# Write-backs of the late weight slabs placed later, and the second group's first loads placed behind the first group's last down slab

### What does this kernel compute?

```
h = rms_norm(x, g1);  proj = h @ w_in               # x: (16, 2048, 1024), w_in: 1024 x 2560
lru_x, lru_gate, q, k, v = split(proj)
out_a = gelu(lru_gate) * rg_lru(conv4(lru_x))       # width 512
out_b = rms_norm((softmax1 - lam * softmax2) @ v)   # 4 heads, block-causal mask
x = x + concat(out_a, out_b) @ w_out                # 1024 x 1024
h = rms_norm(x, g2);  gate, val = split(h @ w_up)   # 1024 x 6144
x = x + (gelu(conv3(gate)) * val) @ w_down          # 3072 x 1024
out = rms_norm(x, gf)
```

### Which lines change?

Two things are changed in the plan, and none in the computation. A write-back of a late slab is looked at as if it were ready 6 us later than its data is. The plain loads of the second group's first three pairs of up slabs, and the loads of x for the second group's output projection, are not placed before the planned end of the first group's last down slab load (`last_dn[0]` is overwritten at each slab, so it holds the last one when the second group is listed).

```diff
+LAG = {"wb2": 6.0}
...
+        n.lag = LAG.get(tag, 0.0)
...
                 for n in av:
-                    t = n.ready + slack.get(e, 0.0)
+                    t = n.ready + slack.get(e, 0.0) + n.lag
...
                         node({"sp": 0.1}, lambda e: e.dma_start(out=wsl_d[si], in_=ap()), reads=bufs + ([b_early] if early else []) + list(more),
-                             writes=[b_slabd[si]], dma=524288, pri=pri, tag="wb")
+                             writes=[b_slabd[si]], dma=524288, pri=pri, tag="wb2" if late else "wb")
...
                 n = node({"sp": 0.1}, lambda e: e.dma_start(out=ap(), in_=wsl_d[si]), reads=[b_slabd[si]] + ([b_gate] if early else []),
-                         writes=bufs, dma=524288, pri=pri, tag="ld", soft=fifo)
+                         writes=bufs, dma=524288, pri=pri, tag="ld", soft=fifo,
+                         behind=[last_dn[0]] if now[0] == 1 and key[0] == "up" and key[1] < 3 else [])
...
-                v = load_x(x_d, gi, t, xr, P_xr, behind=behind)
+                v = load_x(x_d, gi, t, xr, P_xr, behind=list(behind) + ([last_dn[0]] if gi == 1 else []))
...
+        last_dn = {}
...
                     sl = [load_slab(("dn", c2 * 3 + ks, hf), P_F, ringF_, pr) for hf in range(2)]
+                    last_dn[gi] = sl[1].ld
```

More of the change, by code:

```diff
@@ L91 @@
     __slots__ = ("i", "alts", "fn", "reads", "writes", "preds", "succs", "npred", "pri", "tab", "vts", "dma",
-                 "fin", "eng", "ready", "tag", "opens", "visit", "stg", "soft", "npv")
+                 "fin", "eng", "ready", "tag", "opens", "visit", "stg", "soft", "npv", "lag")
 class Sched:
```

### What does the profiler show before the change?

The page is one execution under the profiler, slowest core; times in us unless marked ns, Lnnn a source line. Parts: engine busy times, 40 slices in busy tenths (PEclk is TensorE's granted clock), DMA queues, the critical chain, the costliest instruction groups (busy, mean ns, idle before and its releaser), DMA issues.

```text
span 1786.4 us, 35258 instructions; the slowest of 8 cores (1772.0 to 1786.4 us)
## 1 busy us (share of the span) xinstructions
PE 1687.2 (94%) x11456; PEld 853.4 (48%) x11456; DVE 1193.3 (67%) x2024; ACT 1029.6 (58%) x1393; POOL 394.6 (22%) x660
## 2 busy tenths in 40 slices
PE   6958989989889999999999999999999999999997
PEld 3424444445434555544444445445554555544443
DVE  3579964477662785828975497736967288665834
ACT  4577761367632687725853578536875468932711
POOL 3143622022120221202411152102311013220300
PEclk9968999999999999999999999999999999999999
DMA  9999869647887634437745555536545345543743
GB/s 197 233 227 220 163 154 196 199 130 167 214 210 190 235 132 150 168 116 244 236 157 182 166 174 204 177 131 202 179 164 190 118 151 169 179 156 128 259 142 130
DMA packets 112643, 318.70 MB, mean 178 GB/s; under 512 B 9680, under 2 KB 43728, under 8 KB 112464
## 3 DMA queue, kind: packets, MB, share of 16 engines
q1 hardware_dynamic: 75312, 273.33, 45.8%
q0 software_dynamic: 37152, 43.13, 16.0%
HBM read 291.25 MB, written 59.77 MB: 197 GB/s over the span
## 4 chain that ended last, share of the span: by engine, by line
PE 73%; DMA 14%; DVE 4%; issue 4%; ACT 2%; POOL 1%; DVEq 0%; SPq 0%; POOLq 0%; ACTq 0%
PE pb L854 39%; PE pb L872 23%; PE pb L1096 6%; DMA ringF<-w_up 4%; PE pb L1054 3%; DMA ringA<-wslab 2%; DMA ringF<-w_down 2%; DMA xr<-x 1%; DMA prm<-params 1%; PE pb L821 1%; DMA ringF<-wslab 1%; DMA ringA<-w_in 1%; DVE aT L961 1%; DMA wslab<-Va 1%; DVE facc L961 1%
## 5 line engine op out<-in xcount | busy, mean ns | idle before, releaser
L854 PE MATMUL pb<-hT,ringF 128*128 128x512 bf16 x2896 | 672.2, 380 | 15.4 <-DMA ringF<-w_up 6.2
L854 PEld LDWEIGHTS pb<-hT,ringF 128*128 128x128 bf16 x2896 | 272.1, 98 | 328.1 <-issue 29.7
L872 PE MATMUL pb<-ringF,aT 128*128 128x512 bf16 x1472 | 339.3, 381 | 7.5 <-DMA ringF<-w_down 4.7
L1083 ACT ACTIVATE PT<-pb,prm 128x1024 bf16<-128x1024 f32 (+1 forms) x288 | 294.9, 1061 | 81.3 <-DVE pb L1076 41.3
L840 POOL TENSOR_TENSOR sm<-sm 128x1 f32<-128x1 f32 (+1 forms) x120 | 93.6, 783 | 635.1 <-DVE sm L837 613.9
L1231 DVE TENSOR_TENSOR xf<-pb,xf 128x512 f32<-128x512 f32 x192 | 132.1, 689 | 149.4 <-PE pb L872 148.1
L872 PEld LDWEIGHTS pb<-ringF,aT 128*128 128x128 bf16 x1472 | 141.3, 98 | 175.4 <-issue 16.2
L854 PE MATMUL pb<-hT,ringA 128*128 128x512 bf16 x832 | 197.3, 380 | 6.4 <-DMA ringA<-wslab 3.7
L1216 DVE TENSOR_TENSOR aT<-pb,aT 128x512 bf16<-128x512 f32 x192 | 130.5, 686 | 84.1 <-PE pb L854 80.0
L1096 PE MATMUL pb<-Va,PT 128*128 128x129 bf16 x2176 | 176.1, 223 | 4.6 <-DVE acp L889 2.4
L1096 PEld LDWEIGHTS pb<-Va,PT 128*128 128x128 bf16 x2176 | 145.6, 99 | 71.8 <-issue 23.0
(11 more groups left out here) (137 smaller groups left out, 1874.4 us busy)
## 6 DMA issues: line engine op xcount, KB each, us to landing
ringF<-wslab SPq DMA_DIRECT2D x236, 512.0 KB, 4.6
ringA<-wslab SPq DMA_DIRECT2D x88, 512.0 KB, 5.0
xr<-x SPq DMA_DIRECT2D x50, 512.0 KB, 6.8
x<-xr SPq DMA_DIRECT2D x32, 512.0 KB, 4.4
xf<-x SPq DMA_DIRECT2D x32, 512.0 KB, 11.7
out<-xf SPq DMA_DIRECT2D x32, 512.0 KB, 4.5
wslab<-ringF SPq DMA_DIRECT2D x28, 512.0 KB, 6.4
ringF<-w_up POOLq DMA_DIRECT2D x23, 512.0 KB, 10.1
```

What stands on the lines that cost most here:

```text
L854: last = e.matmul(bank(p), lhsT=w[:, kk, cc * 128:(cc + 1) * 128], rhs=src[:, hf * 4 + kk, :], start=(hf == 0 and kk == 0), stop=(hf == 1 ...
L872: last = e.matmul(bank(p), lhsT=src[:, k0 + hf * 4 + kk, t * 128:(t + 1) * 128], rhs=w[:, kk, :], start=(hf == 0 and kk == 0), stop=(hf == ...
L1083: last_exp = op("act", act_us(2 * wid, ptr=1), lambda e, s=s, pt=pt, wid=wid, h=h: e.activation(out=PT[:, pt.s, :, 0:wid], in_=psum[:, s.s ...
```

### What were the times without the change?

| what | before |
|---|---|
| median of 3 runs | 1797.96 us (1789.45 to 1798.74) |
| the profiled execution's own time | 1788.6 us |
| its span on the slowest core | 1786.4 us (all cores 1772.0 to 1786.4) |
| TensorE matmuls | 1687.2 us busy, 94% of the span |
| VectorE, ScalarE, GpSimd | 1193.3, 1029.6, 394.6 us busy |
| DMA engines' busy share by tenths of the span's first quarter | 9 9 9 9 8 6 9 6 4 7 |
| HBM traffic | 291.25 MB read, 59.77 MB written |

### What happened to the run time?

About level: a run takes 0.3% less time than it did.

The kernel takes 1789.3 us (median of 20 runs) beside 1795.03 us for the kernel before (also 20 runs). The ratio is 0.997, with a 95% interval of 0.9957 to 0.9982: about 5.4 us (3.2 to 7.7), 0.3%, faster. The profiled execution took 1783.88 us.

What follows compares the result with a forecast made beforehand. TensorE was taken to bound the kernel, busy 1687 of 1786 us; 3 to 5 us for write-backs and up to 1.5 us for held loads were summed to 5 us off 1798, about 1793 us, range 1779 to 1805 us.

Steps and rivals of the forecast that it cites:

- The term for the held loads: 300 to 335 us: holding five half-megabyte up slab loads back until the last down casts land gives up to 1.5 us.
- The term for the write-backs: Second group's up projection, 412 to 522 us: ordering 16 write-backs 6 us later lets loads go first, 3 to 5 us.
- The way to the slower side: Second group: 16 later write-backs hold ringF slots, each delaying the next cast about 1 us; with loads missing, about 1809 us.

### Why the forecast of the time held and its split did not

**The forecast.** It said 1793 us, about 5 us or 0.3% less, within half a per cent. The measured ratio is 0.997 (0.9957 to 0.9982), 1789.3 us beside 1795.03 us. The total was right by luck: of the two terms that made it up, 3 to 5 us for the write-backs gave nothing that can be seen, and up to 1.5 us for the held loads gave about 3.

**The main cause, shown.** Plain loads of 512 KB each for the second group, five in all and four of them before the last cast landed, no longer start beside the first group's last casts of w_down. Before, TensorE waited for those casts near 322 us on every core, 2.5 us in the mean. With the slab loads alone held back, which changes five places in SyncE's order and nothing else, the wait was zero on all eight cores and the same work was reached 3.2 us earlier by 353 us. With both sets of loads held and the write-backs left where they were, the kernel took 0.9965 of before (0.9936 to 0.9994), as much as the whole change. This wait accounts for about 3 of the 5.4 us; the interval of the whole change (3.2 to 7.7 us) does not call for more, and where any rest would come from is open.

The x loads are no part of the cause as far as is shown. With them alone held the wait grew to 4.5 us and the ratio was 1.003 (0.9995 to 1.0066), while the last cast took no longer than before (19.1 beside 19.7 us in the mean). Holding them also changed TensorE's order, so that it reads the last cast's slab 2.6 us sooner.

**How it works.** The casts are issued on GpSimd's queue and the loads on SyncE's, so neither waits for the other, but the loads slow the casts. The last three casts on core 0 are issued at the same times within 0.2 us, and the slowest lands after 19.1 us before and 15.3 us after. The Trainium skill, "DMA: Bandwidth & Descriptors", section "Issuing engines are not separate DMA queues", says that transfers started by different engines run on the same 16 DMA engines and interleave; the trace agrees, with those 19.1 and 15.3 us. The held loads cost nothing later, since their first reader is in the second group's up projection, at 384 us on core 0, where they are issued by 331 us and have landed by 338 us.

**The term for the held loads was too small.** It was "up to 1.5 us", from 1.8 us of idle TensorE on one core. That core, though the slowest in total, had one of the shorter waits; the eight had 1.2 to 3.5 us. And the wait costs more than its own length. In the trace of before, cores 1, 2 and 3 waited 3.0 to 3.4 us and ran at half rate (1.2 GHz) for 3.4 to 6.8 us from about the end of the wait. Core 2 before, 315 to 345 us (length, busy us of PE, PEld, DVE, ACT, POOL, then granted clock, DMA share, GB/s):

```profile
315.00:325.00 10.00, 7.92 (x37) 3.42 (x35) 3.62 (x6) 0.00 (x0) 0.00 (x0) 1.00 1.04 249
325.00:332.00 7.00, 5.81 (x14) 2.15 (x16) 0.00 (x0) 0.00 (x0) 0.00 (x0) 0.51 0.82 220
332.00:345.00 13.00, 11.60 (x76) 5.38 (x76) 10.49 (x18) 5.92 (x9) 4.12 (x5) 1.00 0.39 128
```

The same core after:

```profile
315.00:325.00 10.00, 10.00 (x49) 4.52 (x47) 3.90 (x6) 0.00 (x0) 0.00 (x0) 1.00 1.08 236
325.00:332.00 7.00, 6.84 (x32) 2.93 (x30) 3.84 (x6) 3.17 (x5) 0.57 (x1) 1.00 0.98 333
```

Before, 14 matmuls ran in the 7 us at clock 0.51; after, 32 at 1.00. Over the eight cores the half-rate time between 300 and 345 us was 1.7 us in the mean before and zero in every kernel that holds the slab loads. As an estimate, at half rate half of that is lost, 0.85 us; with the 2.5 us of waits that makes about 3.3 us, and 3.2 us were measured with the slab loads held, with or without the x loads (2.9 with the whole change).

**The term for the write-backs was wrong.** It credited 3 to 5 us, since SyncE stood 69.3 us for casts of w_up, with loads behind the waiting write-backs. Placing the write-backs 6 us later (the lag) did remove that: with the lag alone SyncE waited 10.3 us for them. But its waits for matmuls that free a slot rose from 48.2 to 104.9 us, and TensorE's waits for transfers from 345 to 560 us were 10.3 us beside 10.0 and 9.1 us in two traces of before. The loads could not have gone much earlier: the slot that they fill was still being read. The step that failed is the one from a queue's waiting time (69.3 us) to a gain on TensorE (3 to 5 us forecast, none seen). The forecast's own sentence beside it was right, and spoke against the credit: most of what TensorE waits for there is the cast itself, which an order on SyncE does not shorten (7.0 of the 10.0 us in the mean of the cores). With the lag alone the ratio was 0.9985 (0.9953 to 1.0016), which does not differ from 1.

**The way to the slower side.** Write-backs that hold their slots longer and so delay the casts, with 1809 us as the outcome, were named as the danger. At 6 us no loss is shown. With a lag of 20 us and both sets of loads held, the ratio was 1.0015 (0.9994 to 1.0036), and 6.9 us were lost between 353 and 601 us. TensorE's waits for casts from 345 to 560 us stayed at 5.0 us. New were 2.3 us of waits for plain loads into ringF, which stand behind the held slots, and 6.2 us in the mean in which TensorE waited for VectorE's recurrence state, because a matmul that needs it had come sooner in TensorE's order. So in the trace a long lag does lose time, but not by the road that was named.

**What stays open.** Whether holding the x loads adds anything once the slab loads are held: the kernel with both took 0.9965 (0.9936 to 0.9994) and that with the slab loads alone 0.9984 (0.9944 to 1.0025), and the two intervals overlap. Whether the lag of 6 us costs something in the second group: the three traces that hold loads without it show 7.3, 7.5 and 8.0 us of waits for transfers from 345 to 560 us, the two with it 9.9 and 10.3, but two traces of before, also without it, show 10.0 and 9.1. The waits for casts of w_up alone are 4.3 and 5.1 us with that lag and 4.4 with 20 us, beside 2.6 to 3.9 us in the five traces without, which points to a small cost and does not prove it.

### What carries over to other kernels?

A transfer that nobody needs soon is best kept off the DMA engines while a transfer on the critical path is in flight, even when it is issued on another queue; look at the time to landing of the critical one, not at queue order alone. Before reading an experiment on one transfer, compare the order of all engines: here moving the x loads also moved matmuls, and a wait grew that no transfer had lengthened. The waiting time of a DMA-issuing queue is no measure of gain: ask what would have stopped the load next, here the slot. And read a short wait on all cores before sizing it, with the granted clock behind it.

### What did the runs show of the hardware?

A wait of TensorE of a few microseconds can cost more than itself. Around the end of the wait near 322 us three cores of the first trace of before, after 3.0 to 3.4 us of waiting, fell to 1.2 GHz for 3.4, 6.8 and 3.4 us. The clock stayed at 1.00 on the other five, which had waited 1.2 to 2.1 us, or 3.5 us in two pieces (1.4 and 2.1). Length alone does not decide it: in the second trace of before, of two cores that each waited 2.6 us, one fell for 3.4 us and one did not. With the x loads alone held, six cores did, for 3.4 to 10.2 us, after waits of 2.7 to 7.9 us.

Four plain loads of 512 KB on SyncE's queue, issued from 0.3 us behind a cast on GpSimd's queue on, made it land after 19.7 us in the mean of the eight cores; with the first of them issued 7.4 to 11.4 us behind it, it landed after 12.0 us. Four loads of x of the same size, issued 0.7 to 2.4 us behind the cast on GpSimd's own queue, did not show on it: it landed after 12.3 us with both sets of loads held, and with the slab loads beside it after 19.1 us with the x loads and 19.7 without. With the x loads alone held, they themselves took long, 23.5 us in the mean of the cores beside 13.0 us before, where they were issued near 250 us. Core 0, issue to landing:

```profile
L662 POOL DMA_DIRECT2D xr<-x x4: 528/540/545, 306.0 to 307.6; - x4
...
DMA to landing us min/median/max: 22.0/24.1/25.3
```
